# Block attention with a distance penalty: the penalty of near blocks added by TensorE instead of VectorE, in an encoder block on eight cores

## What was changed

The pass of VectorE over the scores of diagonal blocks is gone. For the five flatter heads (7 to 3) a diagonal block is treated as lo for the queries behind it and as hi for those before it, and TensorE adds what the lo form has wrong in the one 128x128 square on the diagonal, with four matmuls of 64 rows by 128 columns; its exponential becomes two activations. For the three steep heads (2 to 0) TensorE adds the distance of every block, with one more pair of matmuls as wide as the scores, and the same four on the diagonal. Flatter heads then have two sums per tile instead of three, steep ones a single sum. Diagonal steps are no longer dealt out between the others. Products are paced by their width, the shares of the projections are cut so that a group ends at the end of a body's share, the ring of exponentials has 10 buffers instead of 11, and two constant tables are loaded in place of one.

```diff
+FLAT = 3
 
 HEADS = (7, 6, 5, 4, 3, 2, 1, 0)
-N_E = 11
+N_E = 10
 N_SLOT = 7
...
-                steps.append(take.pop(0))
+            made = {cat: [dict(pos=pos, h=h, t=t, cat=cat, kb=kb, q=reached(h, t, kb), f=4 * pos + t)
+                          for kb in kbs if reached(h, t, kb)] for cat, kbs in of.items()}
+            if h >= FLAT:
+                own = made["diag"]
+                order = {"lo": [(x, x["q"]) for x in made["lo"]] + [(x, (i, 4)) for i, x in enumerate(own)],
+                         "hi": [(x, (0, i)) for i, x in enumerate(own) if i] + [(x, x["q"]) for x in made["hi"]]}
+                steps += made["lo"] + own + made["hi"]
+            else:
+                all_of = made["diag"] + made["lo"] + made["hi"]
+                order = {"all": [(x, x["q"]) for x in all_of]}
+                steps += all_of
+            for cat, parts in order.items():
+                if not parts:
+                    continue
+                for i, (x, q) in enumerate(parts):
+                    products.append(dict(step=x, q=q, cat_no=len(cats), first=i == 0, last=i == len(parts) - 1))
+                touched = {c * 4 + qb for c in range(2) for _, q in parts for qb in range(*q)}
+                cats.append(dict(cat=cat, h=h, t=t, f=4 * pos + t, touched=sorted(touched), begun=set(), opens=cat == list(order)[0]))
             cats[-1]["final"] = True
     for e, s in enumerate(steps):
         s["e"] = e
         s["begun"] = False
-    for i, s in enumerate(products):
-        s["product"] = i
+    for i, p in enumerate(products):
+        p["product"] = i
+        p["step"]["product"] = i
 
     n, freed = 0, [0, 0, 0]
     for c in cats:
         c["needs"] = list(freed)
         c["before"] = n
...
+        most = 1000 if n >= n_batches else 8 if total < 13 else 16 if alike <= 16 else 12
...
                 break
+            taken += width(products[done])
...
+        share = [max(0.0, high - other[n]) for n in window]
+        upto = [sum(share[:i + 1]) for i in range(len(window))]
+        spent, at = 0.0, 0
+        for i, g in enumerate(groups[pos + 2]):
+            spent += unit_time(g) * units(g)
+            left = len(groups[pos + 2]) - 1 - i
+            end = min(range(at, len(window) - left), key=lambda k: abs(upto[k] - spent))
+            if left == 0:
+                end = len(window) - 1
+            mine = [share[k] + 1e-6 for k in range(at, end + 1)]
+            u, so_far = 0, 0.0
+            for k in range(at, end + 1):
+                so_far += mine[k - at]
+                u1 = units(g) if k == end else round(units(g) * so_far / sum(mine))
+                if u1 > u:
+                    chunks[window[k]].append((g, u, u1))
+                u = u1
+            at = end + 1
+    return chunks
...
                             x["begun"] = x["begun"] or x["pos"] == s["pos"]
+                    apart, own = s["kb"] - 4 * s["t"], s["cat"] == "diag"
+                    ramp = s["h"] < FLAT
                     for c in range(2):
                         mm = h.matmul(out=scoreb[e % 2][:, c, 0:128 * (q1 - q0)],
                                       lhsT=kt[c * 64:(c + 1) * 64, s["kb"] * 128:(s["kb"] + 1) * 128],
                                       rhs=qt[c * 64:(c + 1) * 64, s["t"] * 512 + q0 * 128:s["t"] * 512 + q1 * 128],
-                                      start=True, stop=True)
+                                      start=True, stop=not (ramp or own), skip_group_check=True)
+                    if ramp:
+
+                        x0 = B_RAMP + 512 - 128 * min(max(apart, 0), 4)
+                        r0 = B_ROWS + 128 * s["h"]
+                        for c in range(2):
+                            mm = h.matmul(out=scoreb[e % 2][:, c, 0:128 * (q1 - q0)],
+                                          lhsT=btab[c * 64:(c + 1) * 64, r0:r0 + 128],
+                                          rhs=btab[c * 64:(c + 1) * 64, x0 + 128 * q0:x0 + 128 * q1],
+                                          start=False, stop=not own, skip_group_check=True)
+                    if own:
+                        a = 128 * (apart - q0)
+                        for i in range(4):
+
+                            c, half = i % 2, i // 2
+                            w0, x0 = 128 * s["h"] + (0 if half else 64), B_BEHIND + 128 * half
+                            mm = h.matmul(out=scoreb[e % 2][:, c, a:a + 128],
+                                          lhsT=slopes[c * 64:(c + 1) * 64, w0:w0 + 128],
+                                          rhs=btab[c * 64:(c + 1) * 64, x0:x0 + 128], start=False, stop=half == 1,
+                                          skip_group_check=True)
                     mm.then_inc(scored, 1)
 
                 def values(i):
-                    s = products[i]
-                    q0, q1 = s["q"]
-                    cat = cats[s["cat_no"]]
+                    p = products[i]
+                    s, cat = p["step"], cats[p["cat_no"]]
                     h.wait_ge(exped, s["e"] + 1)
-                    begun = set()
                     for c in range(2):
-                        for qb in range(q0, q1):
+                        for qb in range(*p["q"]):
                             a = 4 * c + qb
-                            begin = s["first"] and a // 3 not in begun
-                            begun.add(a // 3)
+                            begin = a // 3 not in cat["begun"]
+                            cat["begun"].add(a // 3)
                             if begin and cat["needs"][a // 3]:
                                 h.wait_ge(evacuated, cat["needs"][a // 3])
+                            qe = qb - s["q"][0]
                             mm = h.matmul(out=accum[a // 3][:, a % 3, 0:129],
-                                          lhsT=Et[s["e"] % N_E][:, c, (qb - q0) * 128:(qb - q0 + 1) * 128],
-                                          rhs=Vt[s["pos"] % 3][:, s["kb"], 0:129], start=begin, stop=s["last"],
+                                          lhsT=Et[s["e"] % N_E][:, c, qe * 128:(qe + 1) * 128],
+                                          rhs=Vt[s["pos"] % 3][:, s["kb"], 0:129], start=begin, stop=p["last"],
                                           skip_group_check=True)
                     mm.then_inc(valued, 1)
 
...
+                h.dma_start(out=btab, in_=btab_d[:, 0:B_SLOPE]).then_inc(ld_btab, 16)
+                h.dma_start(out=slopes, in_=btab_d[:, B_SLOPE:B_END]).then_inc(ld_slopes, 16)
...
-                    if s["cat"] == "diag":
-                        h.wait_ge(biased, s["diag_no"] + 1)
+                    h.wait_ge(scored, score_no[e])
+                    if s["cat"] == "diag" and s["h"] < FLAT:
                         h.activation(out=Et[e % N_E][:, :, 0:n], in_=scoreb[e % 2][:, :, 0:n], func=AF.Exp,
                                      scale=SCALE).then_inc(exped, 1)
+                    elif s["cat"] == "diag":
+                        if apart:
+                            columns(0, apart, hi)
+                        columns(apart, 4, lo).then_inc(exped, 1)
                     else:
-                        if s["cat"] == "lo":
-                            col = T_LO + (4 * s["t"] - s["kb"] - 1) * 8 + s["h"]
-                        else:
-                            col = T_HI + (s["kb"] - 4 * s["t"] - 4) * 8 + s["h"]
-                        h.wait_ge(scored, score_no[e])
-                        h.activation(out=Et[e % N_E][:, :, 0:n], in_=scoreb[e % 2][:, :, 0:n], func=AF.Exp,
-                                     bias=tabs[:, col:col + 1], scale=SCALE).then_inc(exped, 1)
+                        columns(s["q"][0], s["q"][1], lo if s["cat"] == "lo" else hi).then_inc(exped, 1)
...
-                    if cat["cat"] == "diag":
-                        if cat["f"] >= 2:
-                            h.wait_ge(merged, cat["f"] - 1)
+                    if cat["opens"] and cat["f"] >= 2:
+                        h.wait_ge(merged, cat["f"] - 1)
+                    if cat["cat"] == "all":
                         for a0, a1 in cat["parts"]:
                             h.tensor_copy(out=o[:, a0:a1, 0:129],
                                           in_=accum[a0 // 3][:, 0:a1 - a0, 0:129]).then_inc(evacuated, 1)
                         return
-                    h.wait_ge(evacuated, cat["before"])
+                    if cat["before"]:
+                        h.wait_ge(evacuated, cat["before"])
                     for a, _ in cat["parts"]:
                         j = (0 if cat["cat"] == "lo" else 32) + (a % 4) * 8 + cat["h"]
+                        if cat["opens"]:
+                            h.tensor_scalar(out=o[:, a, 0:129], in0=accum[a // 3][:, a % 3, 0:129], scalar1=qf[:, j:j + 1],
+                                            scalar2=None, op0=ALU.mult).then_inc(evacuated, 1)
+                            continue
```

(101 more changed lines are left out.)

46 lines of the change are left out of this document (20 added, 26 removed).

## The program it belongs to

```python
slopes = 2 ** -(1 .. 8)                     # head 0 is the steepest, head 7 the flattest
for q_blk in blocks_of_128(q):
    s = einsum('bqhcd,bkhcd->bhcqk', q_blk, k) * 64 ** -0.5       # c: two softmax maps a head, dk = 64
    bias = -slopes[:, None, None] * abs(q_pos[:, None] - k_pos[None, :])
    p = softmax(s + bias[None, :, None])
    w = p[:, :, 0] - lam * p[:, :, 1]
    o = einsum('bhqk,bkhd->bqhd', w, v)                           # dv = 128
o = rms_norm(o) * sub_gain * (1 - lambda_init)
```

## Baseline

| | |
|---|---|
| device time, median of 3 runs | 4738.18 us (4258.49 to 4847.77) |
| the profiled execution, its own time | 4257.43 us |
| its span, slowest core | 4255.9 us (cores 4246.3 to 4255.9) |
| mean granted TensorE clock | 0.983 (0.981 on one core) |
| busy | PE 95%, DVE 33%, ACT 27%, POOL 4% |
| the chain that ended last | PE 88%, DVE 6%, issue 2%, ACT 2% |
| bias of diagonal blocks on the chain (L1130) | 3% |

### Its profile

One profiled execution on the slowest core, in us unless ns is written; L12 is line 12 of the kernel. 1 busy time (PEld: TensorE's weight loads), 2 busy tenths in 40 slices (PEclk: granted clock), 3 DMA queues, 4 the chain that ended last, 5 costly groups with the idle time before them and its releaser, 6 DMA issues.

```text
span 4255.9 us, 65723 instructions; the slowest of 8 cores (4246.3 to 4255.9 us)
## 1 busy us (share of the span) xinstructions
PE 4060.0 (95%) x26074; PEld 2072.5 (49%) x26074; DVE 1409.8 (33%) x2375; ACT 1147.6 (27%) x1366; POOL 179.3 (4%) x343
## 2 busy tenths in 40 slices
PE   7999899998967999999999999999999999999998
PEld 4665556565544444444444444444444444444444
DVE  0133333344565511262221212355223512121227
ACT  0277677776652111022010101011110310101010
POOL 1000000000000000000000000000000000000000
PEclk9999999999977999999999999999999999999999
DMA  9514233230142553594444444675437654444441
GB/s 162 80 22 80 41 61 62 41 54 10 31 75 53 131 89 66 111 171 99 72 77 79 75 75 79 117 175 129 81 69 151 127 99 80 74 76 80 76 83 80
DMA packets 62949, 360.86 MB, mean 85 GB/s; under 512 B 6848, under 2 KB 11328, under 8 KB 28224
## 3 DMA queue, kind: packets, MB, share of 16 engines
q0 software_dynamic: 48816, 302.31, 41.3%
q1 hardware_dynamic: 13840, 54.35, 4.1%
HBM read 637.94 MB, written 20.97 MB: 155 GB/s over the span
## 4 chain that ended last, share of the span: by engine, by line
PE 88%; DVE 6%; issue 2%; ACT 2%; DMA 1%; DVEq 0%; POOL 0%; ACTq 0%; POOLq 0%
PE ps L631 39%; PE ps L643 29%; PE ps L556 6%; PE ps L513 6%; PE ps L537 4%; PE ps L510 4%; DVE ps L1130 3%; DVE sb_arena L1148 2%; ACT sb_arena L970 1%; DMA sb_arena<-xt 1%; ACT sb_arena L978 0%; DVE sb_arena L1113 0%; PE ps L663 0%; PE ps L572 0%; ACT sb_arena L1052 0%
## 5 line engine op out<-in xcount | busy, mean ns | idle before, releaser
L631 PE MATMUL ps<-sb_arena 128*128 128x512 bf16 x7680 | 1671.7, 380 | 12.1 <-ACT sb_arena L1052 9.5
L643 PE MATMUL ps<-sb_arena 128*128 128x512 bf16 x5632 | 1217.9, 379 | 0.0
L631 PEld LDWEIGHTS ps<-sb_arena 128*128 128x128 bf16 x7680 | 752.0, 98 | 918.8 <-issue 23.5
L643 PEld LDWEIGHTS ps<-sb_arena 128*128 128x128 bf16 x5632 | 551.0, 98 | 664.0
L978 ACT ACTIVATE sb_arena<-ps,sb_arena 128x1024 bf16<-128x1024 f32 (+1 forms) x630 | 647.3, 1065 | 222.8 <-PE ps L537 209.5
L1062 ACT ACTIVATE sb_arena<-ps 128x512 f32<-128x512 f32 x256 | 152.0, 596 | 1379.7 <-PE ps L631 1379.7
L556 PE MATMUL ps<-sb_arena 128*128 128x129 bf16 x5774 | 416.0, 225 | 20.9 <-DVE sb_arena L1148 13.1
L556 PEld LDWEIGHTS ps<-sb_arena 128*128 128x128 bf16 x5774 | 352.6, 100 | 125.5 <-issue 104.4
L513 PE MATMUL ps<-sb_arena 128*128 128x512 bf16 (+1 forms) x1408 | 353.8, 386 | 56.1 <-DMA sb_arena<-xt 28.8
L1294 DVE TENSOR_TENSOR sb_arena<-sb_arena 128x512 bf16<-128x512 f32 x256 | 176.6, 692 | 683.5 <-ACT sb_arena L1062 683.5
L537 PE MATMUL ps<-sb_arena 64*128 64x512 bf16 (+2 forms) x1516 | 255.2, 384 | 69.2 <-ACT sb_arena L970 63.8
(11 more groups left out here) (71 smaller groups left out, 1122.5 us busy)
## 6 DMA issues: line engine op xcount, KB each, us to landing
sb_arena<-w_up POOLq DMA_DIRECT2D x64, 1024.0 KB, 8.5
sb_arena<-w_dn POOLq DMA_DIRECT2D x64, 1024.0 KB, 8.5
sb_arena<-xt POOLq DMA_DIRECT2D x84, 512.0 KB, 13.1
sb_arena<-w_gate POOLq DMA_DIRECT2D x32, 1024.0 KB, 11.0
sb_arena<-w_o POOLq DMA_DIRECT2D x32, 1024.0 KB, 23.4
sb_arena<-w_br POOLq DMA_DIRECT2D x16, 1024.0 KB, 8.9
sb_arena<-x_own SPq DMA_DIRECT2D x4, 4096.0 KB, 37.7
out<-sb_arena SPq DMA_DIRECT2D x16, 1024.0 KB, 4.0
```

Of the source, the lines that this page charges most:

```text
L631: mm = h.matmul(out=bank[bk], lhsT=w[:, c, :], rhs=x[:, c, :], start=(c == 0), stop=(c == n_c - 1))
L643: mm = h.matmul(out=bank[banks[b]], lhsT=source(8 * k + c, b), rhs=wv[:, c, :], start=(k == 0 and c == 0), stop=(k == 1 and c == 7))
```

## Timing with the edit

The kernel now needs 3.2% less time.

| | before | after |
|---|---|---|
| median of all runs | 4498.75 us (4258.49 to 4847.77, 4 runs) | 4123.55 us (4123.02 to 4887.86, 4 runs) |
| the profiled execution, its own time | 4257.43 us | 4123.63 us |
| its span, slowest core | 4255.9 us | 4122.1 us |
| mean granted TensorE clock | 0.983 | 0.996 |

The ratio is 0.968 (95% interval 0.965 to 0.971): faster by 3.2%, or 133.8 us between the profiled executions. The forecast was 4178 us, 79 us less than before, with a range of 4130 to 4232 us. The direction was right, the size was not: the time lies 6 us under the range.

The account below looks back on a forecast made before the run. TensorE with gaps was the limit in heads 7 to 3, a chain of scores, bias and exponential in heads 1 and 0. Gains of 35 - 6 + 50 = 79 us off 4257.4 gave 4178 us, range 4130 to 4232.

Parts of the forecast that it names:

- Gaps in heads 7 to 3 that could come back: Heads 7 to 3: about 50 of 69 us of TensorE waits at projections, scores and products were expected back.
- What brings them back: the pass and the ends of the groups: Heads 7 to 3: 20.0 us go with VectorE's pass; groups ending before products hide most of the copies' 26 us.
- Four added matmuls on a diagonal step: Heads 7 to 3: four 64-row matmuls on each of 80 diagonal steps cost about 0.2 us, in all 15 us.
- Head 2: Head 2, 68 steps: a second pair of matmuls in every step loses 4 to 10 us.
- Almost no gaps: Head 2: TensorE was taken as almost without idle time, busy 9.87 of 10 us.
- Heads 1 and 0: Heads 1 and 0, 74 steps: from about 140 us to 90 us, a gain of 50.
- The chain: Heads 1 and 0: scores, bias and exponential in sequence; ScalarE waits 44.9 us for the bias, TensorE 28.2 us behind it.
- the longest queue: Heads 1 and 0: without the bias, ScalarE's exponentials take longest, about 65 us; TensorE's work some 60 us at full clock.
- the stalls between tiles: Heads 1 and 0: stalls between tiles were included in the expected 90 us, without a size of their own.
- The clock: Heads 1 and 0: idle TensorE is granted only 0.50 of its clock, 1.2 GHz; its 60 us of work assumed full clock.
- The feared slow side: Heads 1 and 0 stay at 1.2 GHz, added matmuls cost double in heads 7 to 2, waits only move: about 4275 us.
- the doubled price of the added matmuls: Heads 7 to 2, slower case: the added matmuls, which load weights each time, cost double.

## Looking back

### Why the prediction was right in direction and too small

The main cause of the 134 us: waits of TensorE for a chain through VectorE are gone. With only VectorE's pass over the diagonal blocks removed the old kernel fell from 4257.4 to 4185.0 us (72 us); with only the new shares of the projections, whose groups end where their copies can be hidden, it fell to 4229.3 us (28 us), and putting the old shares back into the new kernel cost 37 us; three sums per tile again in the steep heads cost 21 us. The matmuls that do the work instead cost 20 us. These add up to 72 + 37 + 21 - 20 = 110 us; the other 24 us belong to what no run parted: two sums for three in the flatter heads, the new order of the steps, the pacing of products and the clock.

- **Gaps in heads 7 to 3 that could come back: put at 50 us.** This step failed: it was too small by a third, and it is the largest error of the sum. Without the added matmuls the new kernel took 826.8 us for these heads where the old one took 901.3, a gain of 74.5 us with the same work. Of that, 60.8 us are idle time of TensorE (74.8 to 14.1 us), not 50. The other 13.7 us stand in its busy time, which the prediction took as fixed. A part of that is shown: with the pass alone removed, 56 waits went, and busy time fell by 9.8 us besides 23 us of idle time. In front of a wait nothing streams under the end of the last matmul, and the profile books that end as busy: a matmul of 512 columns lasts 0.379 us in the record, and in a row one starts each 0.216 us, so 0.163 us a wait. With the new shares alone 61 waits went, and busy time fell by 1.1 us only, so this price doesn't hold for every wait; no run changed the tail itself.
- **What brings them back: the pass and the ends of the groups.** Right, and nearly right in idle time: 20 us were named for the pass and it gave 23, 26 us for the copies of the groups and the new shares alone gave 25.8. In length the two gave 32.8 and 26.9 us. Of the 74.5 us that leaves 15 (10, if the shares are taken at the 31.6 us that their removal from the new kernel cost), for which the prediction had next to nothing. It falls to two sums for three, the new order of the steps and the pacing of products; no run parted these.
- **Four added matmuls on a diagonal step: put at 0.2 us, 15 us in all.** They cost 6.4 us, 0.08 us a step. The prediction priced them by the length of their records, which holds the same tail, and by which a pair of 512 columns was put at 0.33 us where it holds TensorE for 0.22 us.
- **Head 2: put at 4 to 10 us lost.** It lost 2.1 us. The added matmuls cost 11.4 us there (13 us on the other cores), and the rest of the change gave 9.3 us or more: the pass alone 3.3 us; the new shares 4.9 us when taken out of the new kernel, but nothing when put alone into the old one (109.2 us for 108.2). "Almost no gaps" was read from one slice of 10 us with TensorE busy for 9.87; over the whole head it was idle for 11.1 of 108.3 us.
- **Heads 1 and 0: put at 90 us from 140.** They took 74.7 from 137.8. The chain was named rightly. That ScalarE would be the longest queue is borne out in part: it is busy for 59.3 of 74.6 us and TensorE for 65.1, but without the added matmuls, with 11 us less of TensorE's busy time, the stretch got only 3.8 us shorter. ScalarE's queue was put at 65 us and is 59.3 us; scaling full exponentials by the blocks that are there gives 74 x 211 / 296 x 1.02 = 54 us, so the 65 had a surplus that was not written out. The rest of the error are the stalls between tiles, for which 25 us were left. The single sum had not been given a term of its own, and it removes most of them: three sums brought 19.0 us back. Of the gain of 63.1 us the pass alone gives 36.1. About 12 us, what is left with the 3.8 us of cost counted, belong to order, pacing and the clock, which no run parted.
- **The clock.** It rises as the forecast of 90 us needs, from 0.60 to 1.00 of 2.4 GHz in heads 1 and 0, but it follows rather than leads. Before, it fell from 1.00 to 0.63 in the 10 us in which the projections end and TensorE's busy time drops from 9.9 to 5.5 us, and to 0.52 in the next 10. With idle matmuls that brought it back to 0.90 and left the chain, the old kernel kept 131.8 of its 137.8 us, while with the pass gone the stretch fell to 101.7 us at a clock of only 0.69. The Trainium skill (TensorE: Matmul & The Clock Gate, section What's actually happening) describes the lower clock as the default that activity lifts; with idle matmuls as the only addition, it rose here from 0.60 to 0.90.
- **The feared slow side** did not come: with TensorE busy for 65 of 75 us the last heads ran at full clock, and the doubled price of the added matmuls had no place to arise.

Summed: 33 us of the 55 us that the forecast missed lie in heads 7 to 3 (24 in the gaps, 9 in the added matmuls), 13 in heads 1 and 0, 4 in head 2, and 4 behind attention, where runs of either kernel differ by 1 to 2 us as well.

### What to carry to other kernels

Idle time of TensorE is not all that a wait costs: 56 waits before scores gave 33 us with 23 us of idle time, so 0.18 us each on top. It is an upper estimate, though: 61 waits at the ends of projection groups gave almost nothing besides their gaps. Matmuls added behind others cost their streaming at most (0.22 us for two 64-row matmuls of 512 columns side by side, 0.08 to 0.11 us for four of 128), not the length of their records. An elementwise pass between matmul and exponential is worth moving into TensorE where little else can fill the wait, even for more matmuls: 20 us of them replaced a pass worth 72. When a pass leaves the chain, ask which work of the same engine stands on it next (here the emptying of partial sums, 19 us), and let a piece of filler work end with matmuls behind it that do not need its buffer. And compare the count of matmuls with that of weight loads before idle time is read: a core with 86 missing records showed 22 us of idle time in heads 7 to 3, where one with all of them showed 13.

### What was not expected of the hardware

- The busy time of TensorE fell by 7 us in heads 7 to 3 while 320 matmuls were added to it, and by 13.7 us with the same matmuls: busy time in the profile holds more than streaming.
- Four matmuls of 64 rows by 128 columns with four weight loads, two on each half of the rows, cost 0.08 us a step between the scores of two steps (6.4 us for 80 steps), no more than two streams of 128 columns in a row (by estimate 2 x 128 / 2.4 GHz = 0.107 us, and 0.11 us in the timeline). That some of it fell into waits that were there anyway would explain the difference, and is not shown.
- Some 250 idle matmuls in heads 1 and 0 raised the granted clock from 0.60 to 0.90 and did not lengthen the stretch.
